# A two-layer backbone on one core: layer 1's input weight loaded in layer 0's expert loop, and layer 1's sums as two products of the round 32-bit type

## The edit

Four things are edited. The input weight of layer 1 is loaded by SyncE inside layer 0's expert loop, in two parts (rows 0 to 4 and 5 to 7 of 8), each when the ring slot under it has been used; the order of single and double units at the end of layer 0's loop is changed for it, and two small gain vectors move. The mixer weights of layer 1 are issued by SyncE behind the read of the second tile of expert rows. Layer 0's input weight comes in three column chunks with a semaphore each. In layer 1's loop `back` is a 0/1 matrix of the round 32-bit type (`float32r`); ScalarE writes the weighted rows rounded to that type (`y_hi`), VectorE writes what is left over (`y_lo`), and each token sum is two products that accumulate in a bank.

```diff
@@ -23,6 +23,7 @@
 from concourse import mybir
 F32 = mybir.dt.float32
+F32R = mybir.dt.float32r
 BF16 = mybir.dt.bfloat16
 I32 = mybir.dt.int32
 U32 = mybir.dt.uint32
@@ -111,7 +112,7 @@
 def expert_units(layer):
-    sizes = [1] * 4 + [1, 1, 2] * 15 if active_tiles(layer) == TILES else [2, 2] + ([1] + [2] * 7) * 4
+    sizes = [1] * 4 + [1, 1, 2] * 14 + [2, 1, 1] if active_tiles(layer) == TILES else [2, 2] + ([1] + [2] * 7) * 4
     todo, n = [], 0
     for size in sizes:
         todo.append(tuple(range(n, n + size)))
@@ -376,6 +377,14 @@
         ring = sb("ring", [P, 4 * SLOT])
+        with ExitStack() as placed:
+            def within(name, gap, shape):
+                placed.enter_context(nc.sbuf_tensor(f"{name}_gap", [P, gap], F32))
+                return placed.enter_context(nc.sbuf_tensor(name, shape, F32R))
+
+            y_hi = within("y_hi", 4096 + 2048, [P, 2, D])
+            back = within("back", 3712, [P, 2, LATENT_TILES * P])
+            y_lo = within("y_lo", 12928 - 8192 - 3712 - 2 * LATENT_TILES * P, [P, 2, D])
         arena = sb("arena", [P, ARENA])
         def view(lo, n, *shape):
@@ -432,7 +441,6 @@
         hid_T = view(U + 3200, 512, 2, 2, P)
         hid_x, sig_x = hid[:, 0, :], sig[:, 0, :]
         moe_tmp = view(U + 3712, 1024, 2, 512)
-        back = view(U + 3712, 2 * LATENT_TILES * P, 2, LATENT_TILES * P)
         y_acc = x_rows[:, LATENT_TILES:2 * LATENT_TILES, :]
         acc_bank = [banks[n] for n in (0, 1, 3, 0)]
         prob = view(C, 256, TILES, EXPERTS)
@@ -474,7 +482,8 @@
         w_pool_g = ring[:, 17920:18048].rearrange("p (c n) -> p c n", c=2)
         w_fno_g = ring[:, 18048:18176].rearrange("p (c n) -> p c n", c=2)
         h2_rows = ring[:, 8192:12288].rearrange("p (t n) -> p t n", t=TILES)
-        g_lora = ring[:, 18432:18432 + Q_LORA + KV_LORA]
+        g_q = ring[:, 11776:11776 + Q_LORA]
+        g_kv = ring[:, 18176:18176 + KV_LORA]
         q_T = ring[:, 18432:18432 + 4096].rearrange("p (h n) -> p h n", h=HEADS)
         v_rows = ring[:, 22528:22528 + 2048].rearrange("p (t n) -> p t n", t=TILES)
@@ -525,17 +534,17 @@
         def layer_sems(l):
             named = {name: sem(f"{name}_{l}") for name in (
-                "mods_in", "w_in_in", "w_lora_in", "mixer_in", "w_out_in", "router_in", "norm_sums",
+                "mods_in", "w_lora_in", "mixer_in", "w_out_in", "router_in", "norm_sums",
                 "norm_var", "norm_root", "h_ready", "lora_ready",
                 "q_rotated", "k_ready", "row_max", "p_ready", "x_mixed", 
                 "h2_ready", "h2_stored", "shared_in", "shared_sig", "vals_ready", "routed", "order_ready",
                 "table_ready", "extra_ready", "g_ready", "list_filled", "list_added", "idx_ready", "xt_filled", "xt_drained",
                 "gu_filled", "sig_ready", "hid_ready", "ht_filled", "ht_drained",
                 "d_filled", "y_ready", "e_w", "e_x", "last_gain_in", "x_done", "gate_in", "out_ready",
-                *(("back_ready", "combined", "added") if summed(l) else ("rows_back", "x_done_pool")),
+                *(("back_ready", "high_ready", "combined", "added") if summed(l) else ("rows_back", "x_done_pool")),
             )}
             many = {name: [sem(f"{name}{s}_{l}") for s in range(n)]
-                    for name, n in (("gu_in", 4), ("dn_in", 4), ("gathered", 4), *(() if summed(l) else (("scattered", 2), ("y_in", 4))))}
+                    for name, n in (("w_in_in", 1 if l else 3), ("gu_in", 4), ("dn_in", 4), ("gathered", 4), *(() if summed(l) else (("scattered", 2), ("y_in", 4))))}
             return {**named, **many}
         L = [layer_sems(l) for l in range(DEPTH)]
@@ -558,7 +567,7 @@
         def load_w_in(eng, l, lo, hi):
-            eng.dma_start(w_in[:, lo:hi], a["w_in"][l].rearrange("(k p) n -> p k n", p=P)[:, lo:hi]).then_inc(L[l]["w_in_in"], 16)
+            eng.dma_start(w_in[:, lo:hi], a["w_in"][l].rearrange("(k p) n -> p k n", p=P)[:, lo:hi]).then_inc(L[l]["w_in_in"][0], 16)
         def load_mixer_weights(eng, l):
@@ -573,8 +582,8 @@
             eng.dma_start(w_fno_g, a["w_fno"][l].rearrange("(c b) i o -> (b i) c o", b=2)).then_inc(S["mixer_in"], 16)
             eng.dma_start(w_uq, a["w_uq"][l].rearrange("(k p) n -> p k n", p=P)).then_inc(S["w_lora_in"], 16)
             eng.dma_start(w_ukv, a["w_ukv"][l].rearrange("(k p) n -> p k n", p=P)).then_inc(S["w_lora_in"], 16)
-            eng.dma_start(g_lora[:, 0:Q_LORA], a["g_q"][l].partition_broadcast(P)).then_inc(S["w_lora_in"], 16)
-            eng.dma_start(g_lora[:, Q_LORA:], a["g_kv"][l].partition_broadcast(P)).then_inc(S["w_lora_in"], 16)
+            eng.dma_start(g_q, a["g_q"][l].partition_broadcast(P)).then_inc(S["w_lora_in"], 16)
+            eng.dma_start(g_kv, a["g_kv"][l].partition_broadcast(P)).then_inc(S["w_lora_in"], 16)
             eng.dma_start(w_router[:, :, :], a["w_router"][l].rearrange("(p k) n -> p k n", k=DK)).then_inc(S["router_in"], 16)
             eng.dma_start(r_bias[:, :], a["router_bias"][l].partition_broadcast(P)).then_inc(S["router_in"], 16)
@@ -611,7 +620,9 @@
                 nt = active_tiles(l)
                 if l == 0:
-                    load_w_in(sp, l, 0, DK)
+                    w = a["w_in"][l].rearrange("(k p) n -> p k n", p=P)
+                    for c, (lo, hi) in enumerate(u_chunks(l, 0)):
+                        sp.dma_start(w_in[:, :, lo:hi], w[:, :, lo:hi]).then_inc(S["w_in_in"][c], 16)
                     sp.wait_ge(mod_used, EARLY)
                     load_mixer_weights(sp, l)
@@ -684,6 +695,11 @@
                         refill_down(i - 1)
                 if not summed(l):
                     refill_down(n_units - 1)
+                if l + 1 < DEPTH:
+                    sp.wait_ge(S["d_filled"], unit[EXPERTS - 3] + 1)
+                    load_w_in(sp, l + 1, 0, 5)
+                    sp.wait_ge(S["gu_filled"], unit[EXPERTS - 2] + 1)
+                    load_w_in(sp, l + 1, 5, DK)
                 def load_block(o):
                     e = expert_at(sp.value_load(extra_row[0:1, bass.ds(o + MAX_EXTRA, 1)], min_val=0, max_val=EXPERTS - 1))
@@ -715,6 +731,8 @@
                         elif t:
                             sp.wait_ge(S["x_done"], (t - 1) * (4 - len(POOL_QTRS)) + q + 1)
                         sp.dma_start(y_quarter[q], rows[t][:, :, q * QTR:(q + 1) * QTR]).then_inc(S["y_in"][q], 16)
+                    if t == 1:
+                        load_mixer_weights(sp, l + 1)
             for t in range(LATENT_TILES):
                 sp.wait_ge(L[DEPTH - 1]["out_ready"], t + 1)
                 sp.dma_start(out.rearrange("a (t p) n -> p (a t) n", p=P)[:, t:t + 1], h_rows[:, t:t + 1, :]).then_inc(out_stored, 16)
@@ -916,8 +934,6 @@
                 for step in in_steps(l):
                     if step[0] == "NORM":
                         norm_tile(l, step[1])
-                        if l and step[1] == TILES - 1:
-                            load_mixer_weights(act, l)
                     elif step[0] == "T1":
                         t = step[1]
                         wait_filled(act, l, "T1", t, 0)
@@ -1031,8 +1047,11 @@
                     act.wait_ge(S["d_filled"], i + 1)
                     if summed(l):
+                        act.wait_ge(S["idx_ready"], i + 1)
                         ge(act, S["combined"], 4 * (i - 1))
-                        act.activation(y_g[:, i % 2, 0:512], banks[6][:, :], ACT.Copy).then_inc(S["y_ready"], 1)
+                        for c in range(2):
+                            act.activation(y_hi[:, i % 2, 512 * c:512 * c + 512], banks[6 + c][:, :], ACT.Copy,
+                                           scale=listed[:, i % LISTS, 2:3]).then_inc(S["high_ready"], 1)
                         return
                     act.wait_ge(S["idx_ready"], i + 1)
                     ge(act, S["scattered"][i % 2], 16 * (i // 2))
@@ -1068,16 +1087,15 @@
                     act.wait_ge(S["d_filled"], o + 1 + n_units)
                     if summed(l):
                         act.wait_ge(S["combined"], 4 * (o + n_units))
-                        act.activation(y_g[:, 0, 0:512], banks[6][:, :], ACT.Copy).then_inc(S["y_ready"], 1)
+                        act.wait_ge(S["idx_ready"], o + 1 + n_units)
+                        for c in range(2):
+                            act.activation(y_hi[:, 0, 512 * c:512 * c + 512], banks[6 + c][:, :], ACT.Copy,
+                                           scale=listed[:, n_units % LISTS, 2:3]).then_inc(S["high_ready"], 1)
                         return
                     act.activation(y_g[:, 0, 0:512], banks[6][:, :], ACT.Copy, scale=listed[:, n_units % LISTS, 2:3]).then_inc(S["y_ready"], 1)
                 with act.If(n_extra > 0):
                     block_x(0)
-                if l + 1 < DEPTH:
-
-
-                    load_w_in(act, l + 1, 0, DK)
                 with act.If(n_extra > 0):
                     if not summed(l):
```

(27 more changed lines are left out.)

## The program it belongs to

```python
for l in range(2):
    h, hc = modulate(rmsnorm(x, g_mix[l]), ...), modulate(rmsnorm(xc, g_mix[l]), ...)
    u = h @ w_in[l]                       # w_in[l]: 1024 x 1184
    ...                                   # pooling, Fourier, attention, w_out
    idx, w = route(h2, ...)               # 8 of 64 experts for each token
    for e in experts:                     # gate, up: 1024 x 256, down: 256 x 1024
        y = (silu(h2[rows_e] @ w_gate[l, e]) * (h2[rows_e] @ w_up[l, e])) @ w_down[l, e]
        routed[tokens_e] += y * w_of_row
    x = x + gt2 * (routed + shared)
out = rmsnorm(x, g_final)
```

## Where the time went without the edit

| | us |
|---|---|
| median of 3 runs | 1871.85 |
| lowest, highest | 1865.63, 1875.15 |
| the profiled execution's own time | 1868.23 |
| its span | 1866.2 |
| TensorE busy | 1683.3 (90%) |
| VectorE busy | 676.5 (36%) |
| ScalarE busy | 320.7 (17%) |

### One profiled run, no edit

The page is one execution under the profiler, slowest core; times in us unless marked ns, Lnnn a source line. Parts: engine busy times, 40 slices in busy tenths (PEclk is TensorE's granted clock), DMA queues, the critical chain, the costliest instruction groups (busy, mean ns, idle before and its releaser), DMA issues.

```text
span 1866.2 us, 19876 instructions
## 1 busy us (share of the span) xinstructions
PE 1683.3 (90%) x6998; PEld 777.6 (42%) x6999; DVE 676.5 (36%) x1630; ACT 320.7 (17%) x711; POOL 232.0 (12%) x264
## 2 busy tenths in 40 slices
PE   3999889998999999999999275998799999999996
PEld 1445334544444444444444033544343433433432
DVE  1124454453222222222221274545433333333334
ACT  1222332101111111111111022331111111111111
POOL 1011120001221122111211140001100000000000
PEclk9999998999999999999999687998899999999998
DMA  9554665316799999999998666214799999999992
GB/s 378 206 200 181 229 247 204 129 74 221 265 400 417 414 409 406 407 393 374 392 391 334 243 215 232 96 68 172 277 390 411 406 375 413 373 403 396 378 402 98
DMA packets 114804, 560.79 MB, mean 301 GB/s; under 512 B 21488, under 2 KB 39216, under 8 KB 58000
## 3 DMA queue, kind: packets, MB, share of 16 engines
q1 hardware_dynamic: 82128, 454.81, 61.1%
q0 software_dynamic: 29040, 95.14, 13.7%
q10 hardware_dynamic: 3536, 9.54, 1.3%
HBM read 557.25 MB, written 30.47 MB: 315 GB/s over the span
## 4 chain that ended last, share of the span: by engine, by line
PE 83%; DVE 6%; issue 4%; DMA 4%; ACT 1%; SPq 1%; ACTq 1%; DVEq 0%
PE bank L1942 31%; PE bank L1950 16%; PE bank L1687 14%; PE bank L1974 7%; PE bank L1930 5%; PE bank L1856 2%; DMA mods<-in_w_mod 2%; PE bank L1702 2%; DMA ring<-in_w_in 2%; PE bank L1653 2%; DVE ring L1218 1%; PE bank L1955 1%; PE bank L1811 1%; PE bank L1846 1%; ACT arena L883 0%
## 5 line engine op out<-in xcount | busy, mean ns | idle before, releaser
L1942 PE MATMUL bank<-ring,arena 128*64 128x512 f32 (+1 forms) x2064 | 595.0, 596 | 10.3 <-issue 10.3
L1942 PEld LDWEIGHTS bank<-ring,arena 128*64 128x64 f32 (+1 forms) x2064 | 218.8, 153 | 325.6 <-issue 321.3
L1950 PE MATMUL bank<-ring,arena 128*64 128x512 f32 (+1 forms) x1032 | 307.9, 600 | 1.6 <-ACT arena L1053 1.6
L1687 PE MATMUL bank<-ring,arena 128*128 128x512 f32 (+3 forms) x720 | 286.7, 555 | 20.0 <-ACT arena L928 9.4
L1535 DVE TENSOR_TENSOR arena<-arena,bank 128x256 f32<-128x256 f32 x84 | 35.4, 421 | 540.5 <-PE bank L1942 477.6
L797 POOL DMA_INDIRECT arena<-h_d,row_idx x84 | 97.4, 1159 | 968.4 <-DVE row_idx L1405 524.3
L1687 PEld LDWEIGHTS bank<-ring,arena 128*128 128x128 f32 x720 | 134.6, 198 | 159.8 <-issue 131.2
L1950 PEld LDWEIGHTS bank<-ring,arena 128*64 128x64 f32 (+1 forms) x1032 | 104.6, 152 | 162.0 <-issue 161.4
L1702 PE MATMUL bank<-ident,arena 128*128 128x128 f32 (+1 forms) x382 | 61.2, 297 | 85.0 <-issue 42.9
L1974 PE MATMUL bank<-arena 128*128 128x512 f32 x272 | 131.2, 605 | 1.2 <-DVE arena L1498 1.2
L1048 ACT ACTIVATE arena<-bank 128x256 f32<-128x256 f32 x84 | 32.2, 383 | 546.2 <-PE bank L1942 546.2
(11 more groups left out here) (203 smaller groups left out, 1181.2 us busy)
## 6 DMA issues: line engine op xcount, KB each, us to landing
ring<-in_w_gate SPq DMA_DIRECT2D x128, 1024.0 KB, 8.4
ring<-in_w_up SPq DMA_DIRECT2D x128, 1024.0 KB, 12.1
ring<-in_w_down SPq DMA_DIRECT2D x128, 1024.0 KB, 13.1
mods<-in_w_mod POOLq DMA_DIRECT2D x41, 1024.0 KB, 4.9
ring<-expert_rows SPq DMA_DIRECT2D x12, 1024.0 KB, 7.0
ring<-in_w_out SPq DMA_DIRECT2D x2, 4096.0 KB, 14.6
ring<-in_w_in SPq DMA_DIRECT2D x1, 4736.0 KB, 34.6
ring<-in_w_in ACTq DMA_DIRECT2D x1, 4736.0 KB, 18.7
```

The costliest lines, as they stand in the source:

```text
L1687: mm = pe.matmul(b[:, 0:cols], lhs(k), rhs(k), start=(k == 0), stop=(k == n - 1))
L1942: mm = pe.matmul(split(bank[part, :], (2, FE)), x_gT[:, x, k, part], slot_gu(w)[:, :, k, :], start=(k == 0), stop=(k == DK - 1))
L1950: mm = pe.matmul(banks[6 + c][part, :], hid_T[:, x, k, part], slot_dn(w)[:, k, 512 * c:512 * c + 512], start=(k == 0), stop=(k == 1))
```

## Forecast, written ahead of the run

The prediction took the transfers, at best 413 GB/s, to bound layer 1's expert loop once the sums were cheaper. Loop 25 + boundary 18 + start 4 = 47 us, less a few for a longer chain: 1871.9 - 44 = 1828 us, range 1806 to 1852.

## Measured

Change in run time: -2.7%.

The kernel after the change takes 1822.8 us (median of 4 runs, 1817.5 to 1825.3) against 1873.5 us (median of 4, 1865.6 to 1876.1): ratio 0.973, 95% interval 0.969 to 0.977. The profiled execution took 1821.2 us, with a span of 1819.1 us.

What follows compares the result with a forecast made beforehand.

Steps and rivals of the forecast that it cites:

- 25 us less in layer 1's expert loop: Layer 1's expert loop: 18 us from faster loading plus 7 us less TensorE work behind the last byte.
- 18 at the boundary of the layers: Between the layers: 8 us off VectorE's wait for expert rows, 8 off TensorE's wait for ScalarE, 2 for earlier mixer weights.
- 4 at the start: Kernel start: of TensorE's 4.3 us wait for the whole input weight, 4 us go, the first column chunk being under half.
- a quarter of the fp32 product's 0.94 us: Token sums in layer 1's loop: a product of the round type was assumed to cost 0.24 us, with no row to show it.
- The way to slower: Layer 1's token sums: round products cost as much as fp32, adding 3.8 us per unit; about 1978 us, chance of slower 0.06.
- 1.9 us per unit saved, 65 us in all.: Layer 1's expert loop: token sums costing 3.8 us in each of 34 units become 1.9 us cheaper per unit for TensorE.
- TensorE cannot keep that: then the transfers set the pace.: Layer 1's loop: the 65 us saving is capped by transfers, at 385 GB/s against 413 GB/s at best.
- 18 forecast: Layer 1's loop: over roughly 450 us of loading left, going from about 393 to 413 GB/s gives 18 us.
- 7 forecast: End of layer 1's loop: TensorE's 24 us of work behind the last byte shrinks by 7 us, with less backlog and shorter sums.
- the first term: Boundary: VectorE's 19.1 us wait for the first expert rows falls by 8 us with the input weight already there.
- the second: Boundary: 8 us off TensorE's 9.4 us wait for ScalarE issuing mixer weights, and 2 us more for those weights landing earlier.
- The 2 us for mixer weights that land earlier: Boundary of the layers: 2 us gained, beyond the 8 us off TensorE's wait for ScalarE, from mixer weights landing earlier.

## Afterwards

### Why the prediction was right, and which of its steps missed

The forecast was 1828 us (1806 to 1852), by 25 us less in layer 1's expert loop, 18 at the boundary of the layers and 4 at the start, with 3 taken back for a longer chain before each sum; 1822.8 us was measured, beside 1873.5 us. The total and the direction were right. In the loop the forecast sized TensorE's saving at twice what it was, and at the boundary two misses cancel.

**Main cause.** Of 47.1 us of span, 28.8 us come from layer 1's loop (530.6 to 501.8 us) and 17.4 us from the boundary and the stages up to that loop (278.1 to 260.7 us). With only the token sums changed and all transfers left as before, the kernel took 1837.3 us beside 1866.0 us, and its loop 500.8 us: the loop's gain is the cheaper sums alone.

**The price of a product.** The forecast assumed a quarter of the fp32 product's 0.94 us, with no row to show it. That held: products of the round type follow each other at 0.23 us. The first behind another kind takes 0.31 to 0.34 us, so that four sums of two products are 2.13 us (1.03 before the flip of the hidden rows, 1.10 behind), against 3.63 us for four fp32 ones (1.82 and 1.81), not 1.9 against 3.8. The way to slower, a product as dear as an fp32 one, is out. The Trainium skill, FP8 and Floating Point Precision, section "TensorE Precision Notes", says that a true fp32 product goes through the array four times and that a reduced one reads fp32 cut short; the trace agrees, 0.23 us against 0.91 us on the mean of two.

**"1.9 us per unit saved, 65 us in all."** This step missed. TensorE's unit of two experts fell from 15.59 to 14.58 us, by 1.0 us and not by 1.9. Of the 0.9 us that are lacking, 0.4 are the price above (1.50 us saved, not 1.9), and most of the rest was lost inside the unit: between the up products and the flip of the hidden rows lies a chain of 1.43 us, ScalarE's sigmoid and VectorE's two multiplications. Before the change a list and two fp32 sums, 1.78 us together, hid it; the new sums are done sooner, and TensorE stands still for 0.46 us by the starts (0.29 us by the profile's wait, 10.5 us in all). So the first two sums gave 0.34 us instead of 0.95, the last two 0.68. 1.01 us in 33 units is 33 us. The forecast read that TensorE never waits in this loop; in the loop's first unit, which has no sums to do, the trace of the kernel before has it waiting 1.43 us at this very place.

**"TensorE cannot keep that: then the transfers set the pace."** In this the forecast was half right. With a third of the loop's bytes taken away the loop fell only from 501.8 to 497.4 us: the transfers took back 4.4 us, not the 40 us that the forecast let them take (65 less 25). With half of the sums' products left out instead, the loop fell only to 499.9 us, though with the bytes gone as well it took 491.1 us. So TensorE's own limit in the changed kernel is 497.4 us, and that of the transfers at most 499.9 us. As an estimate, 15 experts (47.2 MB) and nearly 2 MB of gathered rows in 8 units need 117 us at the 419 GB/s that the transfer engines moved, and TensorE's 8 units take 116.1 us in the kernel with a third of the bytes gone.

**Why the number came out all the same.** The forecast counted from the transfers, and that limit it had about right: the last expert weight landed 493.1 us behind the start of the loop, not 513.2, which is 20.1 us gained (18 forecast), and the work behind it up to the last down product fell from 17.4 to 8.7 us (7 forecast). The 18 us are themselves a slip: 450 us at 413 instead of 393 GB/s save 22 us. It was luck that TensorE's limit, 32 us further up than forecast, came to lie beside that of the transfers and not above it. The forecast had 413 GB/s as the ceiling, the best stretch before. The Trainium skill, DMA: Bandwidth & Descriptors, section "Where 436 GB/s comes from", puts the ceiling of the fabric at 435 GB/s; this loop reached 419 to 421. The same section says that for transfers between HBM and SBUF the HBM side, about 358 GB/s for a core, binds; the measurement here is above that, and it decides.

**The boundary.** The forecast took off 8 us for the input weight that no longer shares the engines with the first expert rows, and 8 + 2 us for ScalarE's issuing of the mixer weights. With the input weight alone put back the stage grew by 10.0 us and VectorE's wait for the rows from 11.3 to 18.7 us; with the mixer weights alone put back it grew by 6.9 us and TensorE's wait for ScalarE from 1.5 to 9.2 us. Sum forecast 18, sum measured 16.9: the first term was 2 us too small and the second 3 us too large. The 2 us for mixer weights that land earlier had no wait behind them: no trace shows VectorE waiting for them at the gain vectors.

**The start.** Forecast 4 us, found 2.7: the wait for the weight is gone, but ScalarE's drain of the first flipped tile comes 1.9 us later than TensorE is ready, so only the part above that was to be had.

**Not forecast.** Layer 0's loop took 608.6 and 609.8 us in the two traces with its old order of units and 612.5 to 614.0 us in the six with the new one, 612.6 us also where the input weight was not loaded in it. So the load inside the loop costs nothing that these traces show, and the new order (single units last) some 3 us: near its end TensorE waits 3.4 to 3.7 us for weights, where the longest such wait had been 2.5 and 2.9 us, and behind that stop the granted clock is at 0.5 for 3 to 7 us in all six traces, and nowhere in this loop behind its first 10 us in the two with the old order. The order was never changed by itself, so the 3 us stay a reading of traces.

### What to carry to other kernels

When a group of products gets cheaper, look at what its time was hiding: here 1.8 us of sums and a list covered a 1.4 us chain of two other engines, and a third of what the products saved (0.46 of 1.50 us) ended in that wait. A unit that lacks the group, here the first of the loop, shows the chain before anything is changed. Two limits that lie within a few per cent of each other give almost the same forecast, so a right total does not show which one holds; taking bytes away and taking work away, each alone and then both, does. A large load is best issued before the stretch whose first transfer others wait for, and by an engine on whose order nobody waits.

### What the runs showed of the hardware

- A product 128x128 by 128x512 of the round 32-bit type takes 0.23 us at a granted clock of 1.00, an fp32 one 0.91 us on the mean of two; changing between kinds cost about 0.1 us each time (0.34 and 0.31 us for the first). The new kind is no dearer to write: ScalarE's 128x512 copy with a factor took 683 ns, against 687 ns for an fp32 result. VectorE's product less a second tile took 746 ns, against 751 ns for its plain product with a factor and an fp32 result, which is not the same operation.
- HBM traffic of 419 to 421 GB/s over stretches of 20 us and more, at a DMA share of 1.01 to 1.02, did not slow TensorE's products: gate and up stayed at 7.09 us per unit, with 419 GB/s as with 287.
- TensorE's stops of 3.4 to 3.7 us near the end of layer 0's loop (six traces) and one of 1.7 us in layer 1's loop (second products left out) were followed by a granted clock of 0.5 (1.2 GHz) for 3.4 us, once for twice that, before it was 1.00 (2.4 GHz) again. A record of a 128x512 fp32 product took 1.02 to 1.08 us in the one in layer 1, against 0.59 us, and the stretch cost about 1.7 us. Other stops of up to 2.9 us, in layer 0's loop with the old order of units, were followed by none.
